# Hybrid decoder trunk: query and key blocks copied whole with second heads moved by DMA, forget gates in 128 rows, five PSUM banks in turns for the filler matmuls

**Profile.** One profiled execution on the slowest core, in us unless ns is written; L12 is line 12 of the kernel. 1 busy time (PEld: TensorE's weight loads), 2 busy tenths in 40 slices (PEclk: granted clock), 3 DMA queues, 4 the chain that ended last, 5 costly groups with the idle time before them and its releaser, 6 DMA issues.

```text
span 3894.4 us, 58186 instructions; the slowest of 8 cores (3876.5 to 3894.4 us)
## 1 busy us (share of the span) xinstructions
PE 3493.5 (90%) x19864; PEld 1803.2 (46%) x19864; DVE 1930.5 (50%) x3306; ACT 1811.1 (47%) x2969; POOL 216.3 (6%) x274
## 2 busy tenths in 40 slices
PE   6778989999877889999977888999997788899997
PEld 3335445554434444555433444455543354455554
DVE  4842474443783356444477236544467524744435
ACT  4857741122585873111367685221137768412223
POOL 1001000000001000000000100000000000000000
PEclk8998999999999999999998999999999889999998
DMA  8031033333313013333321301333340121333322
GB/s 210 12 39 33 26 66 44 39 39 55 88 22 41 24 44 60 39 39 39 79 58 23 41 26 57 50 39 39 39 120 7 23 40 39 66 39 39 39 28 87
DMA packets 215208, 187.99 MB, mean 48 GB/s; under 512 B 15548, under 2 KB 205500, under 8 KB 210828
## 3 DMA queue, kind: packets, MB, share of 16 engines
q0 software_dynamic: 200640, 97.07, 20.4%
q1 hardware_dynamic: 11404, 53.37, 4.1%
q10 hardware_dynamic: 2880, 33.82, 2.4%
HBM read 238.11 MB, written 43.20 MB: 72 GB/s over the span
## 4 chain that ended last, share of the span: by engine, by line
PE 77%; ACT 9%; DVE 6%; issue 6%; DMA 1%; ACTq 0%; another core or an unknown queue 0%; DVEq 0%; SPq 0%
PE ps L889 23%; PE ps L925 22%; PE ps L820 6%; PE ps L846 5%; PE ps L698 5%; PE ps L871 4%; PE ps L796 3%; ACT ARENA L1156 3%; PE ps L752 2%; PE ps L656 2%; DVE HID L1312 1%; ACT HQ L1041 1%; DVE ARENA L1266 1%; PE ps L822 1%; DVE ZT L1224 1%
## 5 line engine op out<-in xcount | busy, mean ns | idle before, releaser
L1134 ACT ACTIVATE ARENA<-ps 128x512 f32<-128x512 f32 (+2 forms) x640 | 318.8, 515 | 1302.2 <-PE ps L889 1295.4
L925 PE MATMUL ps<-HID,WBA 128*128 128x512 bf16 (+2 forms) x5120 | 908.0, 339 | 11.1 <-DVE HID L1368 7.7
L889 PE MATMUL ps<-ZT,WBA 128*128 128x512 bf16 (+2 forms) x5120 | 897.4, 338 | 0.0
L925 PEld LDWEIGHTS ps<-HID,WBA 128*128 128x128 bf16 x5120 | 467.5, 98 | 445.9 <-issue 20.3
L889 PEld LDWEIGHTS ps<-ZT,WBA 128*128 128x128 bf16 x5120 | 464.7, 98 | 429.1
L1156 ACT ACTIVATE ARENA<-ps 128x768 bf16<-128x768 f32 (+5 forms) x768 | 569.0, 780 | 164.4 <-PE ps L822 79.0
L1368 DVE TENSOR_TENSOR HID<-ARENA 128x512 bf16<-128x512 f32 (+2 forms) x640 | 366.2, 587 | 509.0 <-ACT ARENA L1134 509.0
L1416 DVE TENSOR_TENSOR HQ<-ps,HQ 128x512 f32<-128x512 f32 (+2 forms) x640 | 366.9, 586 | 503.9 <-PE ps L925 503.0
L820 PE MATMUL ps<-HQ 70*128 70x144 bf16 (+5 forms) x1792 | 406.0, 314 | 85.7 <-ACT ARENA L1156 74.7
L846 PE MATMUL ps<-ARENA,HID 128*128 128x144 bf16 (+5 forms) x1792 | 403.0, 316 | 30.9 <-ACT HID L1179 25.3
L752 PE MATMUL ps<-ZT,WBA 128*128 128x512 bf16 (+2 forms) x1280 | 274.1, 370 | 112.2 <-ACT HQ L1041 103.5
(11 more groups left out here) (109 smaller groups left out, 2795.3 us busy)
## 6 DMA issues: line engine op xcount, KB each, us to landing
WBA<-w_up POOLq DMA_DIRECT2D x64, 512.0 KB, 5.9
WBA<-w_dn POOLq DMA_DIRECT2D x64, 512.0 KB, 5.9
hsp<-HQ SPq DMA_DIRECT2D x12, 2048.0 KB, 7.2
HQ<-hsp ACTq DMA_DIRECT2D x12, 2048.0 KB, 7.8
WBA<-w_in POOLq DMA_DIRECT2D x40, 512.0 KB, 6.9
ARENA<-hin SPq DMA_DIRECT2D x16, 512.0 KB, 8.7
WBA<-w_out POOLq DMA_DIRECT2D x16, 512.0 KB, 9.0
hout<-MR SPq DMA_DIRECT2D x15, 512.0 KB, 2.6
```

Source lines behind the costliest of these rows:

```text
L889: x = mm_(PS[k % 4][:, 0:n], lhsT=w[:, kc, mm * 128:mm * 128 + 128], rhs=ZT[:, kc, t0:t0 + n], start=(kc == 0), stop=(kc == 7))
L925: x = mm_(PS[4 + k % 4][:, 0:n], lhsT=w[:, kc, mm * 128:mm * 128 + 128], rhs=HID[:, kc, t0:t0 + n], start=(kc == 0), stop=(kc == 7))
L1134: act_(out=RL[k % 4][:, 0:n], in_=PS[k % 4][:, 0:n], func=AF.Relu).then_inc(*KUA.up((l, g, u, mm, ti)))
```

**Starting point.**

| what | value |
|---|---|
| time, median of 3 runs | 3895.53 us (3892.38 to 4385.4) |
| profiled execution, its own time | 3895.5 us |
| its span on the slowest core | 3894.4 us |
| spans of the eight cores | 3876.5 to 3894.4 us |
| TensorE matmuls busy | 3493.5 us, 90% |
| VectorE busy | 1930.5 us, 50% |
| ScalarE busy | 1811.1 us, 47% |
| GpSimd busy | 216.3 us, 6% |
| chain that ended last | TensorE 77%, ScalarE 9%, VectorE 6%, issue 6%, DMA 1% |

**Task.**

```python
for l in range(DEPTH):
    z = rmsnorm(h, attn_norm_g[l])
    proj = z @ w_in[l]
    q, k, v, f_logit, xr, yr = jnp.split(proj, splits, axis=-1)
    log_f = jax.nn.log_sigmoid(f_logit.astype(jnp.float32) + b_f[l].astype(jnp.float32))
    attn = forgetting_attention(qh, kh, vh, log_f).reshape(B, T, ATT_W)
    xc = causal_depthwise_conv(xr, conv_w[l], conv_b[l])
    hr = rg_lru(xc, w_gate_a[l], b_gate_a[l], w_gate_x[l], b_gate_x[l], lru_L[l])
    rec = hr * jax.nn.gelu(yr)
    mix = jnp.concatenate([rmsnorm(attn, attn_out_g[l]), rmsnorm(rec, rec_out_g[l])], axis=-1)
    h = h + mix @ w_out[l]
    z = rmsnorm(h, mlp_norm_g[l])
    u = jax.nn.relu(z @ w_up[l])
    h = h + (u * u) @ w_down[l]
# forgetting_attention: logit[t,s] = q_t.k_s/sqrt(Dh) + c[t] - c[s], causal, with
c = jnp.cumsum(log_f, axis=1)
```

**Modification.** Three parts. First, a query or key block leaves PSUM in one copy of 128 partitions; 40 DMAs per layer on the SyncE queue then move its second head from partitions 64 to 127 to partitions 0 to 63 of the next slot, and the gate rows are loaded after them. Second, the exponentials of the forget gates are stored to DRAM and loaded as 128 rows of 129 columns (16 rows for each head); logarithm, cumulative sum and the split in three pieces run there, and a filler item with a triangular matrix adds the totals of the rows before. Third, the fillers from the second part on take the banks 6, 7, 1, 2, 3 in turns, and gate matmuls wait for the fillers in their banks. Semaphore declarations and one DRAM tensor are left out below.

```diff
--- before.py
+++ after.py
@@ -70,12 +70,26 @@
     items = [("f", ti) for ti in range(5)] + [("qk",) + k for k in QK_ITEMS]
-    cuts = [0, 7, 15, 23, 31, 39, 45]
+    items.insert(26, ("tri", 0))
+    cuts = [0, 7, 15, 23, 32, 40, 46]
     return [items[a:b] for a, b in zip(cuts, cuts[1:])]
 
 
 FILL = front_fill()
 FILLS = [it for part in FILL for it in part]
+
+FBANK = [(6, 7)[i % 2] for i in range(len(FILL[0]))] + [(6, 7, 1, 2, 3)[i % 5] for part in FILL[1:] for i in range(len(part))]
+FPREV = [max([i for i in range(k) if FBANK[i] == FBANK[k]], default=None) for k in range(len(FILLS))]
+
+
+def fill_tile(k):
+
+    return [n - 1 for n, part in enumerate(FILL) for _ in part][k]
+
+
+def fill_last(n, banks):
+
+    return [max(ks) for ks in ([k for k in range(len(FILLS)) if FBANK[k] == b and fill_tile(k) == n] for b in banks) if ks]
 
...
@@ -318,6 +333,7 @@
     mones_bf = sb("mones_bf", [128, 128], BF16)
+    tri_bf = mones_bf.rearrange("p (h k) -> p h k", k=16)
     neg_bf = sb("neg_bf", [128, 128], BF16)
@@ -356,9 +372,17 @@
     RRS = take([128, 512], F32)
+
+    FB = take([128, 129], F32)
+    FC = take([128, 129], F32)
+    FD = take([128, 129], F32)
+    FP = take([128, 3, 129], BF16)
+    FO = take([128, 8], F32)
+    FT = take([128, 8], BF16)
     off[0] = 0
     PT = [take([128, 2, 512], BF16) for _ in range(4)]
     OT = take([128, 7, 512], F32)
+    assert off[0] <= arena_bytes - 8192
     off[0] = arena_bytes - 8192
@@ -375,10 +399,7 @@
 
-    FL = HQ[96:104, 0:T]
-    FC = HQ[96:104, T:2 * T]
-    FPa = HQ[96:104, 2 * T:2 * T + 3 * T // 2].bitcast(BF16).rearrange("p (k t) -> p k t", t=T)
-    FP = [FPa[:, k] for k in range(3)]
+    FL = [HQ[96:104, 2048 + t0:2048 + t0 + n] if ti < 4 else HQ[96:104, 6144:6144 + n] for ti, (t0, n) in enumerate(TT)]
     V = HIDf[:, 0:17 * 768].rearrange("p (i c) -> p i c", c=768)
...
@@ -552,6 +576,15 @@
         load_units(NWB)
+
+        e.wait_ge(*FON[0])
+        nc.gpsimd.memset(tri_bf, 1.0).then_inc(*TRI.up(0))
+        e.wait_ge(*TRI[0])
+        nc.gpsimd.affine_select(out=tri_bf, in_=tri_bf, pattern=[[-16, 8], [0, 16]], compare_op=ALU.is_ge, fill=0.0,
+                                base=0, channel_multiplier=1).then_inc(*TRI.up(1))
+        e.wait_ge(*TRI[1])
+        nc.gpsimd.affine_select(out=tri_bf, in_=tri_bf, pattern=[[16, 8], [1, 16]], compare_op=ALU.is_gt, fill=0.0,
+                                base=0, channel_multiplier=-1).then_inc(*TRI.up(2))
         for l in layers:
@@ -590,16 +623,43 @@
 
+        def gate_sums(l):
+
+            sem = FFO.up(l)[0]
+            for ti, (t0, n) in enumerate(TT):
+                e.wait_ge(*KFA[l, ti])
+                nc.sync.dma_start(out=ff[:, t0:t0 + n], in_=FL[ti]).then_inc(sem, 16)
+            e.wait_ge(*FFO[l])
+            if l > 0:
+                e.wait_ge(*KFD[l - 1, "c"])
+            else:
+                e.wait_ge(*LT[16, 1])
+            e.wait_ge(*NP[(l, 0, 4)])
+            nc.sync.dma_start(out=FB, in_=ff.rearrange("h (k j) -> (h k) j", j=129)).then_inc(*FFI.up(l))
+
+        def second_heads(l, items, sem):
+
+            for w, u, mm, ti in items:
+                e.wait_ge(*KQA[l, w, u, mm, ti])
+                dst = Q[ti] if w == "q" else K[ti]
+                nc.sync.dma_start(out=dst[0:64, 4 * u + 2 * mm + 1, :], in_=dst[64:128, 4 * u + 2 * mm, :]).then_inc(sem, 16)
+
         def gate_rows(l):
 
-            sem = FQK.up(l)[0]
+            sem = KQS.up(l)[0]
+            second_heads(l, QK_ITEMS[:34], sem)
             e.wait_ge(*KFD[l, "p2"])
             if l == 0:
                 e.wait_ge(*FON[0])
             else:
                 e.wait_ge(*FQK[l - 1])
-            nc.sync.dma_start(out=fq[0:3].rearrange("k h t -> h k t"), in_=FPa).then_inc(FSP.up(l)[0], 16)
-            nc.sync.dma_start(out=fk[3:6].rearrange("k h t -> h k t"), in_=FPa).then_inc(FSP.sem, 16)
+            fsem = FSP.up(l)[0]
+            for k in range(3):
+                for dst in (fq[k], fk[3 + k]):
+                    nc.sync.dma_start(out=dst.rearrange("h (k j) -> (h k) j", j=129), in_=FP[:, k, :]).then_inc(fsem, 16)
+            second_heads(l, QK_ITEMS[34:], sem)
+            e.wait_ge(*KQS[l])
+            sem = FQK.up(l)[0]
             e.wait_ge(*FSP[l])
...
@@ -704,6 +765,9 @@
                 e.wait_ge(*KRD[l, "cb", n, c])
+                if n > 0 and c < 2:
+                    for k in fill_last(n - 1, ((1,), (2, 3))[c]):
+                        evicted(k)
                 if c >= 2:
@@ -726,13 +790,23 @@
 
+            def evicted(k):
+                if FILLS[k][0] == "f":
+                    e.wait_ge(*KFA[(l,) + FILLS[k][1:]])
+                elif FILLS[k][0] == "tri":
+                    e.wait_ge(*KFA[l, 6])
+                else:
+                    e.wait_ge(*KQA[(l,) + FILLS[k][1:]])
+
             def fill(it):
                 k = FILLS.index(it)
-                ps = PS[6 + k % 2]
-                if k >= 2 and FILLS[k - 2][0] == "f":
-                    e.wait_ge(*KFA[(l,) + FILLS[k - 2][1:]])
-                elif k >= 2:
-                    e.wait_ge(*KQB[(l,) + FILLS[k - 2][1:]])
+                ps = PS[FBANK[k]]
+                if FPREV[k] is not None:
+                    evicted(FPREV[k])
+                if FBANK[k] < 4:
+                    e.wait_ge(*KRA[l, "i", fill_tile(k), 2 if FBANK[k] == 1 else 3])
+                elif FPREV[k] is not None:
+                    pass
                 elif l == 0:
@@ -745,6 +819,13 @@
                     x.then_inc(*KFP.up((l, it[1])))
+                elif it[0] == "tri":
+
+                    e.wait_ge(*KFD[l, "t2"])
+                    e.wait_ge(*TRI[2])
+                    for k in range(3):
+                        x = mm_(ps[:, 0:1], lhsT=tri_bf.rearrange("p h k -> p (h k)"), rhs=FT[:, k:k + 1], start=(k == 0), stop=(k == 2))
+                    x.then_inc(*KFP.up((l, 5)))
                 else:
@@ -787,7 +868,8 @@
                 elif i < 4:
-                    e.wait_ge(*KQB[(l,) + qk[-1]])
+                    for k in fill_last(4, (6, 7)):
+                        evicted(k)
                 elif i % 2 == 0:
@@ -799,8 +881,9 @@
 
-            e.wait_ge(*KQB[(l,) + qk[-1]])
+            e.wait_ge(*KQA[(l,) + qk[-1]])
             e.wait_ge(*KRA[l, "n1", 4])
+            e.wait_ge(*KQS[l])
             e.wait_ge(*FQK[l])
@@ -1020,25 +1103,29 @@
                 t0, n = TT[it[-1]]
-                ps = PS[6 + FILLS.index(it) % 2]
+                ps = PS[FBANK[FILLS.index(it)]]
                 if it[0] == "f":
                     e.wait_ge(*KFP[l, it[1]])
                     e.wait_ge(*KRD[l, "sm2", -1])
                     for j in range(2):
                         e.wait_ge(*HSP[j][l])
                         e.wait_ge(*ND[(l, 0, j), 7])
-                    act_(out=FL[:, t0:t0 + n], in_=ps[0:8, 0:n], func=AF.Exp, bias=SM[0:8, 20:21], scale=-1.0).then_inc(*KFA.up((l, it[1])))
-                    if it[1] == 4:
-                        e.wait_ge(*KFA[l, 4])
-                        act_(out=FL, in_=FL, func=AF.Ln, bias=1.0).then_inc(*KFA.up((l, 5)))
+                    act_(out=FL[it[1]], in_=ps[0:8, 0:n], func=AF.Exp, bias=SM[0:8, 20:21], scale=-1.0).then_inc(*KFA.up((l, it[1])))
+                elif it[0] == "tri":
+                    e.wait_ge(*KFP[l, 5])
+                    if l > 0:
+                        e.wait_ge(*KFD[l - 1, "c8"])
+                    act_(out=FO[:, 7:8], in_=ps[:, 0:1], func=AF.Copy).then_inc(*KFA.up((l, 6)))
                 else:
                     _, w_, u, mm, ti = it
                     e.wait_ge(*KQP[l, w_, u, mm, ti])
                     e.wait_ge(*HSP[ti][l])
                     e.wait_ge(*ND[(l, 0, ti), 7])
+                    if w_ == "k" and ti < 2:
+                        e.wait_ge(*FFO[l])
+
                     dst = Q[ti] if w_ == "q" else K[ti]
-                    act_(out=dst[0:64, 4 * u + 2 * mm, :], in_=ps[0:64, 0:n], func=AF.Copy).then_inc(*KQA.up((l, w_, u, mm, ti)))
-                    act_(out=dst[0:64, 4 * u + 2 * mm + 1, :], in_=ps[64:128, 0:n], func=AF.Copy).then_inc(*KQB.up((l, w_, u, mm, ti)))
+                    act_(out=dst[:, 4 * u + 2 * mm, :], in_=ps[:, 0:n], func=AF.Copy).then_inc(*KQA.up((l, w_, u, mm, ti)))
 
@@ -1106,6 +1193,9 @@
                     evict(it)
+                if n == 0:
+                    e.wait_ge(*FFI[l])
+                    act_(out=FB, in_=FB, func=AF.Ln, bias=1.0).then_inc(*KFA.up((l, 5)))
                 if n + 2 < 5:
@@ -1315,22 +1405,35 @@
 
-                if n == 0:
+                if n == 1:
                     e.wait_ge(*KFA[l, 5])
-                    v.tensor_tensor_scan(out=FC, data0=FL, data1=FL, initial=0.0, op0=ALU.add, op1=ALU.max).then_inc(*KFD.up((l, "c")))
-                if n == 1:
+                    v.tensor_tensor_scan(out=FC, data0=FB, data1=FB, initial=0.0, op0=ALU.add, op1=ALU.max).then_inc(*KFD.up((l, "c")))
                     e.wait_ge(*KFD[l, "c"])
```

(43 more changed lines are left out.)

**Outcome.** Run time went down by 1.5%.

| | before | after |
|---|---|---|
| median time | 3893.52 us (5 runs) | 3845.99 us (5 runs) |
| lowest time | 3892.38 us | 3823.61 us |
| ratio of the runs | | 0.9848, 95% interval 0.9828 to 0.9868 |
| span of the median core, profiled execution | 3882.7 us | 3821.1 us |
| VectorE busy, slowest core | 1930.5 us | 1889.7 us |

By the medians of all five runs the change takes off 3893.52 - 3845.99 = 47.5 us. Some runs of either kernel are longer because the cores of one die show a lower granted clock (4385.4 us before, 4099.15 and 4233.93 us after); the ratio leaves them out, and so do the medians 3893.1 and 3834.9 us, which are 58.2 us or 1.5% apart.

A forecast was written before the change was run, and what follows sets the result against it. The prediction took each layer's front as a loop through TensorE, ScalarE and VectorE, ScalarE fullest. Winning 20 of TensorE's 46 idle us per layer, 80 in all, gave 3895.5 - 80 = 3815 us, range 3770 to 3872.

The forecast's parts named there:

- the outcome over 2%: Whole kernel faster by over 2%, chance 0.5; within 2% had 0.46, slower by over 2% had 0.04.
- A copy of 128 partitions takes no longer than one of 64: ScalarE's query and key copies in the fronts: assumed, so that dropping the second half copies removes 81.8 us.
- ScalarE loses 22 us per layer: Each layer's front: second half copies, 81.8 us in all, and most of the 7.7 us logarithm leave ScalarE.
- VectorE loses some 10 us per layer, and this helps: Each layer's front: the 2064-column scan, 17.8 us, and passes of 9.2 and like ones shrink to 129 columns.
- Five banks let TensorE run ahead, so most of the 103.5 us of bank waits goes: Front fillers: TensorE runs ahead of ScalarE's long passes and loses most of its 103.5 us wait for second half copies.
- TensorE's and VectorE's own work comes next; 20 of the 46 idle us of TensorE per layer can be had: Each layer's front: own work of 110 to 121 us bounds next, so 20 of 46 idle us are won, 80 in all.
- The DMAs land behind the value projection: 40 small DMAs and the gates' round trip per layer hide before attention, which starts 32 us after the last front matmul.
- The way to the other side: Fronts: new waits for gates' round trip, stored gates and filler banks cost about 9 us per layer net, giving 3930 us.

**Why the prediction was right, and where its terms were off.**

The main cause of the 47.5 us: one whole copy in place of two half copies leaves ScalarE less to do, 24 us per layer with the shorter logarithm, in a front where TensorE's xr and yr matmuls, VectorE and ScalarE wait for each other tile by tile. The whole copies, with their DMAs and the new gates but with the old two banks, made the four fronts 54.9 us shorter (794.0 to 739.1 us) of the 61.7 that the whole change took off, and the new gates without the whole copies took off nothing (794.0). With all else of the change in place but two half copies per block, the fronts lasted 783.0 us and the kernel's time stood at 0.9992 of the time before.

The forecast was 3815 us, 80 us less than before, with a range of 3770 to 3872; measured was 3845.99. The direction, the stage and the mechanism on ScalarE were right, the size was put too high, and the outcome over 2% that was given the larger chance (0.5 against 0.46) did not come. The range was wide enough for a fall of 24 to 126 us; the 80 in it was chosen and not worked out. Point by point:

1. *A copy of 128 partitions takes no longer than one of 64.* Right: 507 ns in the mean after, 505 and 511 for the two halves before.
2. *ScalarE loses 22 us per layer.* Right: 146.98 to 122.95 us of busy time in layer 1's front, 24 us.
3. *VectorE loses some 10 us per layer, and this helps.* The amount was right (140.14 to 129.45 us), the worth was not. With only the gates changed the fronts last 794.0 us, exactly as before. In the changed kernel VectorE's work does count in part: taking 33.2 us from its convolution shortened the fronts by 12.8. The gate passes stood at the end of VectorE's work for a tile and the convolution near its start, and ScalarE was fuller in the one kernel than in the other; which of the two made the one slack and the other not was not tried.
4. *Five banks let TensorE run ahead, so most of the 103.5 us of bank waits goes.* The wait went and the time did not come with it. The five banks gave 6.8 us of fronts beside whole copies (739.1 to 732.3) and 11.0 beside half copies (794.0 to 783.0). TensorE met the same ScalarE one step later: its wait at the matmuls that sum the squares of the recurrent branch rose from 22.2 to 94.6 us. With these sums moved behind the fillers the wait moved again, to the xr and yr matmuls, and the fronts became 15 us longer.
5. *TensorE's and VectorE's own work comes next; 20 of the 46 idle us of TensorE per layer can be had.* This is the term that was mis-sized: 61.7 / 4 = 15.4 us per layer. The 46 us were read from a window of 167 us that left out the first 29 us of the front, where ScalarE was busy for only 13.65 us; over the whole front of 196 us TensorE and ScalarE were both busy for 75% and VectorE for 72%, so ScalarE was no fuller than TensorE. TensorE's idle time was taken for the thing to be won, and its work for the next bound. For the fillers that doesn't hold: with half of every query and key sum left out the front of layer 1 had 22 us less of TensorE's work, and the fronts lasted 730.5 us in place of 732.3. What a saving is worth is read from the runs: 84.8 us less copying by ScalarE gave 54.9 us with two banks and 50.7 with five (65% or 60%, the new DMAs included), 33.2 us less of VectorE's convolution gave 12.8 (39%), and the fillers' matmuls nearly nothing. Per layer, then, the 22 to 24 us saved on ScalarE were worth 54.9 / 4 = 13.7 us, the shorter gate passes nothing that can be seen, and the three more banks 6.8 / 4 = 1.7 us, which makes the 15.4.
6. *The DMAs land behind the value projection.* Right: the value projections last 128.3 us in all after and 127.1 before, and no wait for these DMAs is among TensorE's. The DMAs of the second heads (HQ<-HQ; these are the 96 of 512 columns, of 160) take 1.9 us from issue to landing in the median:

```profile
HQ<-HQ SPq DMA_DIRECT2D x96, 64.0 KB, 1.9
```

7. *The way to the other side: new waits for the gates' round trip, for the stored gates and for the banks.* They did not come: ScalarE's list of waits in layer 1's front after the change has no DMA in it, only TensorE and VectorE, and over the whole span TensorE's gate matmuls waited 12.3 us for ScalarE where it had been 12.5. ScalarE's longest waits in that front are:

```profile
ACT ARENA L1102 <- PE ps L759: 15.7, 15, 2.3
ACT HQ L1128 <- PE ps L833: 13.5, 11, 1.9
ACT L1152 <- DVE MR L1372: 5.4, 3, 2.3
```

The rest of the gap between 80 and 47.5 us is not in the work: by the fronts the change is worth 61.7 us, by the median core 61.6, and without the runs of over 4000 us by the medians 58.2 (3893.1 and 3834.9). The median of all five, 3845.99 us, is the profiled execution. Its slowest core is 0, whose front and value projection in layers 0 and 3 ran at a lower granted clock than those of core 5 (layer 3: 186.0 and 38.2 us for 179.3 and 32.0, at 0.84 and 0.79 for 0.90 and 0.96). This is the value projection of layer 3 on core 0:

```profile
core 0: us, PE busy (x) PEld busy (x) DVE busy (x) ACT busy (x) POOL busy (x), PEclk, DMA share, GB/s
3047.00:3085.00 38.00, 37.19 (x140) 15.03 (x140) 6.96 (x13) 8.01 (x14) 7.29 (x6) 0.79 0.52 64
```

Why these two cores were granted less there stays open; the lowest run, 3823.61 us, has a mean clock of 0.963 to 0.966 on every core.

**What to carry to other kernels.**

The longest wait of an engine says where it stands still, not what its end is worth: if the engine waits at many places for the same partner, a freed buffer may only move the wait to the next place in its order, as here. Before counting idle time as gain, ask which work the stage has to go round. The busy share doesn't tell: ScalarE and TensorE were both busy for 75% of the stage before and VectorE for 72%, and of what was taken from ScalarE's copies 60 to 65% came back, from VectorE's convolution 39%, from TensorE's fillers nearly nothing. Such a figure belongs to the work taken out and not to the engine: VectorE's gate passes, 10.6 us per layer, gave nothing. A run that leaves out part of the work in question and is used for its time alone settles what that work is worth.

The Trainium skill, Perfetto Trace Analysis, under "Optimization Strategies" of its DMA section, says to optimize the engines that block the critical path when the matmul engine waits for others. The runs agree, with the sharper reading that the engine to relieve here was the partner and not the buffer between the two: whole copies by ScalarE were worth 54.9 us, three more banks 6.8.

**What the runs showed of the hardware.**

Behind a long wait TensorE's next matmuls ran at a lower clock. These are the sums of squares behind the long wait, in the kernel before and after (line, count, ns minimum, median and maximum):

```profile
L726 PE MATMUL ps<-ARENA,ones_bf x80: 226/377/634, 151.5 to 3107.6; 128*128 128x512 bf16 x48, 128*128 128x384 bf16 x16, 128*128 128x144 bf16 x16
```
```profile
L790 PE MATMUL ps<-ARENA,ones_bf x80: 226/586/634, 147.7 to 3042.6; 128*128 128x512 bf16 x48, 128*128 128x384 bf16 x16, 128*128 128x144 bf16 x16
```

The median of the same 80 matmuls rose from 377 to 586 ns. It was 377 ns too with whole copies and the old two banks, and with the sums moved behind all fillers, where they wait 20.4 and 14.2 us in all; it was 586 with five banks and half copies, where they wait 124.7. These are stretches around one such wait, 8.9 us long:

```profile
core 5: us, PE busy (x) PEld busy (x) DVE busy (x) ACT busy (x) POOL busy (x), PEclk, DMA share, GB/s
1107.00:1115.00 8.00, 0.00 (x0) 0.00 (x0) 6.83 (x13) 8.00 (x7) 0.00 (x0) 0.68 0.32 51
1110.00:1120.00 10.00, 4.74 (x12) 1.75 (x13) 8.81 (x15) 6.98 (x8) 0.00 (x0) 0.50 0.06 15
1120.00:1140.00 20.00, 19.88 (x132) 11.07 (x131) 14.02 (x26) 14.41 (x27) 1.75 (x2) 1.00 0.45 63
```

TensorE did nothing from 1107 to 1115 us, and the granted clock fell within that idle time (0.68 in the mean). It stayed at 0.50, the lower of the two levels (1.2 GHz of 2.4), through the sums of squares, and was back at 1.00 from 1120 us on, with TensorE at work. The Trainium skill, TensorE: Matmul & The Clock Gate, in Part 1, says that throttled is the state the engine falls back to and that activity releases it; the rows agree. What this cost the kernel was not measured; the mean granted clock of layer 1's front was 0.92 before and 0.90 after.
